# VectorE's low parts of queries and compressed probabilities placed behind those of the transposed probabilities

**Trace summary.** How to read it: one execution, slowest core, us unless ns; L and a number is a source line. 1 busy time by engine, 2 the same in 40 slices (tenths; PEclk the granted TensorE clock), 3 DMA queues, 4 the chain that set the end, 5 groups by cost and what they waited for, 6 DMA issues and landing times.

```text
span 3088.2 us, 52132 instructions
## 1 busy us (share of the span) xinstructions
PE 2898.9 (94%) x19771; PEld 2765.0 (90%) x19771; DVE 1883.2 (61%) x3302; ACT 1114.5 (36%) x2297; POOL 496.9 (16%) x444
## 2 busy tenths in 40 slices
PE   7999999999999999999888888888899999999999
PEld 6999999999999998999777677775698999999999
DVE  6323357766677752467456676674625777666773
ACT  3000123333333331332356555564513333333331
POOL 4112330000000031000254333332233000000000
PEclk9999999999999999999789999998899999999999
DMA  3111111111111113310100000002030111111112
GB/s 119 48 41 48 42 34 49 49 35 46 48 48 48 48 42 104 136 44 31 54 1 1 1 1 1 1 22 83 22 113 31 52 45 48 38 48 48 48 48 79
DMA packets 52738, 142.26 MB, mean 46 GB/s; under 512 B 8618, under 2 KB 23850, under 8 KB 51242
## 3 DMA queue, kind: packets, MB, share of 16 engines
q1 hardware_dynamic: 52586, 140.22, 13.1%
HBM read 125.53 MB, written 18.73 MB: 47 GB/s over the span
## 4 chain that ended last, share of the span: by engine, by line
PE 72%; DVE 15%; ACT 6%; issue 5%; POOL 1%; DMA 1%; SPq 0%; DVEq 0%; ACTq 0%; POOLq 0%
PE acc L121 40%; PE acc L454 7%; PE acc L896 7%; DVE x L700 3%; PE acc L1520 3%; PE aux L1579 3%; PE aux L454 3%; PE acc L473 2%; ACT p L1705 2%; DVE nmax L1996 2%; DVE pt_l L1647 2%; ACT pt_h L1654 1%; DVE clo L684 1%; PE acc L1485 1%; POOL p L1776 1%
## 5 line engine op out<-in xcount | busy, mean ns | idle before, releaser
L121 PE MATMUL acc<-mhi,whi 128*128 128x364 f32 x1536 | 342.8, 332 | 10.8 <-DVE mlo L187 10.8
L121 PE MATMUL acc<-mhi,wlo 128*128 128x364 f32 x1536 | 340.4, 330 | 0.0
L121 PE MATMUL acc<-mlo,whi 128*128 128x364 f32 x1536 | 340.1, 330 | 0.0
L121 PEld LDWEIGHTS acc<-mhi,whi 128*128 128x128 f32 x1536 | 268.1, 189 | 12.7 <-issue 10.2
L103 ACT ACTIVATE whi<-raw 128x1024 fp32r<-128x1024 f32 x112 | 117.9, 1053 | 428.1 <-PE acc L121 400.9
L121 PEld LDWEIGHTS acc<-mlo,whi 128*128 128x128 f32 x1536 | 268.6, 189 | 0.0
L121 PEld LDWEIGHTS acc<-mhi,wlo 128*128 128x128 f32 x1536 | 268.3, 189 | 0.0
L1776 POOL TENSOR_SCALAR p<-p,coef,gates 128x640 f32<-128x640 f32 (+7 forms) x256 | 199.7, 787 | 380.1 <-DVE coef L1942 379.4
L454 PE MATMUL acc<-bh,chi 128*128 128x272 f32 x1176 | 246.8, 291 | 9.5 <-DVE x L700 9.5
L454 PE MATMUL acc<-bl,chi 128*128 128x272 f32 x1176 | 242.9, 288 | 0.0
L454 PE MATMUL acc<-bh,clo 128*128 128x272 f32 x1176 | 242.7, 288 | 0.0
(11 more groups left out here) (261 smaller groups left out, 6535.2 us busy)
## 6 DMA issues: line engine op xcount, KB each, us to landing
raw<-in_w_units_dram SPq DMA_DIRECT2D x168, 512.0 KB, 3.2
rraw<-in_w_rows_dram SPq DMA_DIRECT2D x9, 1024.0 KB, 5.2
x<-in_xT_dram SPq DMA_DIRECT2D x8, 546.0 KB, 8.3
x_spill<-x SPq DMA_DIRECT2D x1, 4368.0 KB, 16.4
x<-x_spill SPq DMA_DIRECT2D x8, 546.0 KB, 4.4
out_yT_dram<-x SPq DMA_DIRECT2D x8, 546.0 KB
cc<-in_cmp_pool_dram SPq DMA_DIRECT2D x16, 256.0 KB, 2.8
out_s_win_dram<-in_cache_win_dram SPq DMA_DIRECT2D x1, 3968.0 KB
```

The source lines that it names most:

```text
L121: ins = pe.matmul(st.acc[:, 3 * m_set + n, 0:PIECE], w[:, slot, c:c + P], h[:, k, n * PIECE:(n + 1) * PIECE], start=(k == 0 and n_pass == ...
```

**Timings so far.**

| what | before |
|---|---|
| median of 3 runs | 3087.53 us (3085.63 to 3090.74) |
| the profiled execution's own time | 3089.98 us |
| its span | 3088.2 us |
| PE busy | 2898.9 us (94%) |
| DVE busy | 1883.2 us (61%) |
| ACT busy | 1114.5 us (36%) |
| POOL busy | 496.9 us (16%) |
| granted TensorE clock, mean | 0.972 |

**Task.**

```python
def chunk(args):                                        # 128 queries
    s_c = jnp.einsum('bqgrd,bngd->bqgrn', qc, kc) * scale   # compressed keys
    p_c = masked_softmax(s_c, m_c)
    o_c = jnp.einsum('bqgrn,bngd->bqgrd', p_c, vc)
    imp = p_c.sum(axis=3)
    ...                                                 # blocks chosen by imp
    top_v, top_i = lax.top_k(imp, k_sel)
    ...
    p_s = masked_softmax(s_s, m_s[:, :, :, None, :])    # selected blocks
    o_s = jnp.einsum('bqgrk,bgqkd->bqgrd', p_s, vg)
    ...
    p_w = masked_softmax(s_w, m_w)                      # window
    o_w = jnp.einsum('bqgrk,bkgd->bqgrd', p_w, wr[:, :, 1])
    return gc[..., 0:1] * o_c + gc[..., 1:2] * o_s + gc[..., 2:3] * o_w
```

**Modification.** The low parts of queries (`qb`) and of compressed probabilities (`pct`) are made at the end of VectorE's work on the step, behind `pt_low`, where they stood ahead of it. The bodies of the branches are moved to functions of their own; what they wait for and signal is as before. The order of the other engines is unchanged.

```diff
+    def query_low(n, i, half):
+
+        hs = slice(8 * half, 8 * half + 8)
+        dve.wait_ge(st.q_hi, 2 * i + half + 1)
+        dve.tensor_tensor(st.qb[:, i % 2, hs, :], st.sets[n % 2].rearrange("p (h t) -> p h t", t=P),
+                          st.qa[:, i % 2, hs, :].bitcast(F32), ALU.subtract).then_inc(st.set_free[n % 2], 1)
+
+    def compressed_low(n, i):
+
+        dve.wait_ge(st.pct_hi, i + 1)
+        dve.tensor_tensor(st.pct[:, i, :, 1, :], st.sets[n % 2][:, 0:512].rearrange("p (g t) -> p g t", g=NKV),
+                          st.pct[:, i, :, 0, :].bitcast(F32), ALU.subtract).then_inc(st.set_free[n % 2], 1)
...
         if plan.unit_at(n - 1):
             coefficients(plan.unit_at(n - 1))
-        if n < len(plan.items):
...
-            if kind == "qt" and i < 8:
...
-            if kind == "pct" and i < 8:
...
-            if kind == "cmp":
...
-            elif kind in ("u", "su"):
...
+        it = plan.items[n] if n < len(plan.items) else (None, None)
+        if it[0] == "cmp":
+            with_mask(n, it[1])
+        elif it[0] in ("u", "su"):
+            maximum(n, it)
         if plan.unit_at(n - 2):
             pt_low(dve, st, plan, plan.unit_at(n - 2))
+        if it[0] == "qt" and it[1] < 8:
+            query_low(n, it[1], it[2])
+        elif it[0] == "pct" and it[1] < 8:
+            compressed_low(n, it[1])
         for key in plan.finish.get(n, []):
```

More of the change, by code:

```diff
@@ L1942, in coefficients, with with_mask, maximum @@
         dve.reciprocal(coef, st.sums[:, un % 4, 0:nh]).then_inc(st.coef_step, 1)
+    def query_low(n, i, half):
[7 more added lines that the diff above has]
+                          st.pct[:, i, :, 0, :].bitcast(F32), ALU.subtract).then_inc(st.set_free[n % 2], 1)
+    def with_mask(n, i):
+        rows, nk = ROWS[i], 32 if i < 8 else 64
+        s = st.sets[n % 2][0:rows, 0:NH * nk].rearrange("p (h k) -> p h k", h=NH)
+        pc = st.pc[0:rows, 0:NH * nk].rearrange("p (h k) -> p h k", h=NH)
+        former = {7: 6, S_TILE: 7}.get(i, i - 1)
+        dve.wait_ge(st.s_ready, n + 1)
+        if former >= 0:
+            dve.wait_ge(st.s_ready, plan.index[("pct", former)] + 1)
+        add = (st.cadd_p[:, i, :] if i < 8 else st.cadd_s[0:rows, :]).unsqueeze(1).to_broadcast([rows, NH, nk])
+        dve.tensor_tensor(pc, s, add, ALU.add).then_inc(st.set_free[n % 2], 1)
+        taken(st, dve, n)
+        dve.tensor_reduce(st.cmax[0:rows, :], pc, AX.X, ALU.max).then_inc(st.c_max, 1)
+    def maximum(n, it):
+        un, nh = plan.unit[it], plan.n_heads(it)
+        s = st.sets[n % 2]
+        dve.wait_ge(st.s_ready, n + 1)
+        if it[0] == "su":
+            dve.tensor_tensor(s[:, PAST:PAST + 8], s[:, PAST:PAST + 8], st.smask[:, :], ALU.add).then_inc(
+                st.su_masked, 1)
+            dve.wait_ge(st.su_masked, 2 * it[1] + it[2] + 1)
+        w, stride = Plan.width(it)
+        offset = plan.parts(it)[1]
+        if nh == 1:
+            scores = s[:, offset:offset + w].unsqueeze(1)
+        else:
+            scores = s[:, 0:nh * stride].rearrange("p (h k) -> p h k", h=nh)[:, :, 0:w]
+        dve.tensor_reduce(st.nmax[:, un % 4, 0:nh], scores, AX.X, ALU.max, negate=True).then_inc(st.max_ready, 1)
     due = {}
@@ L1956, in dve_attention @@
             coefficients(plan.unit_at(n - 1))
-        if n < len(plan.items):
[L1958 to L1963, removed]
-            if kind == "qt" and i < 8:
[L1965 to L1968, removed]
-            if kind == "pct" and i < 8:
-                dve.wait_ge(st.pct_hi, i + 1)
-                dve.tensor_tensor(st.pct[:, i, :, 1, :], s[:, 0:512].rearrange("p (g t) -> p g t", g=NKV),
-                                  st.pct[:, i, :, 0, :].bitcast(F32), ALU.subtract).then_inc(free, 1)
-            if kind == "cmp":
[L1974 to L1983, removed]
-            elif kind in ("u", "su"):
[L1985 to L1997, removed]
```

**Effect.** About level: a run takes 0.3% less time than it did.

The changed kernel takes 3083.98 us (median of 12 runs, 3075.48 to 3090.83), the kernel before 3090.35 us in the same series (12 runs, 3085.63 to 3100.75). The ratio is 0.997, with a 95% interval of 0.9956 to 0.9984: faster by 9.3 us, between 4.9 and 13.6 us. The two medians differ by 6.4 us, inside that interval. Times of one kernel spread by 15 us here, so the ratio is the result and not the difference of two single times; on the 3087.53 us quoted ahead of the prediction it gives 3078.3 us. The profiled execution took 3079.0 us, its span is 3077.2 us at a mean granted clock of 0.972.

What follows compares the result with a forecast made beforehand. No engine was taken as full; tiles pass between TensorE, ScalarE and VectorE, whose waits count. Gains of 10.5 us (tiles 4 to 6) and 1.5 us (tiles 0 to 3), less 1 us, took 3087.5 to 3076.5 us, range 3071 to 3083.

Steps and rivals of the forecast that it cites:

- Which wait ends last: Tile 6: TensorE idles 2.85 us for low parts that VectorE makes only after the query copy and a 1.23 us subtraction.
- The size in tiles 4 to 6: Both TensorE idle stretches, 2.85 and 0.64 us in tile 6, nearly vanish: 3.5 us per tile, 10.5 us in all.
- such a loss: Some 1 us of the 12.0 us gain may be lost where freed time runs into the softmax chain.
- Tiles 0 to 3: Query tiles 0 to 3, one place each, have shorter waits and were given 1.5 us in all.
- The other side: Query and compressed low parts end up to 1.15 us later in ten places, delaying score buffers: near 3099 us; chance slower 0.03.

**Why the prediction was right, and where its sum was not.**

The main cause of the gain is that TensorE no longer stands still for the low parts of the transposed probabilities behind query items. Its waits before the products with the values in tiles 4 to 6 fell from 9.2 us to 2.0 us. The stretch around the compressed and query items, from the coefficients ahead of the compressed item to the score maximum behind the second query item, fell from 13.9, 14.2 and 14.8 us to 9.8, 10.2 and 10.5 us in these tiles. With the queries' low parts alone moved it took 10.6, 11.0 and 11.3 us. With the new order in tiles 4 to 6 alone the kernel was faster by a ratio of 0.9956, at least as much as the whole change (0.997).

- **Which wait ends last.** The prediction said that TensorE waits for the low parts, which VectorE makes only after the query's subtraction. Right. With the new order of the subtractions, but VectorE still waiting for ScalarE's copy first, the next score maximum came only 0.6 us earlier in tile 6, and the stretch was still 2.9 us shorter, some 1.5 us of it by the clock, because the products started earlier.
- **The size in tiles 4 to 6.** The prediction took the two idle times of TensorE in tile 6, 2.85 and 0.64 us, as gained nearly whole, 3.5 us per tile. The observed 4.0 to 4.2 us is near that, but it is made of other terms. Of the 3.49 us of idle time 1.14 us remained: 0.43 us still before the products, and 0.71 us of a new wait for the softmax before the next scores. The prediction had named such a loss, but gave it 1 us in all. What made up for it was a term that it lacked, the clock. That the two errors nearly cancel, and the size per tile came near, is luck. At full clock throughout, the stretch of tile 6 took 12.42 us with the compressed part alone moved, and 10.51 us with both: the query part is worth 1.9 us there. The compressed part is worth another 0.8 us (11.34 us with the query part alone, against 10.51 us), 2.7 us together. No trace of the kernel before kept full clock in this stretch; an estimate from these figures is 12.42 + 0.83 = 13.25 us. The trace with the wait for the copy kept took 11.87 us, 1.4 us less, so about half of the 2.7 us is the order of the subtractions and half the work done inside the wait.
- **The clock.** What is left in tiles 5 and 6, 1.4 us (3.99 us in all, less 1.77 us for the query part and 0.82 us for the compressed part) and 1.5 us (4.24 - 1.91 - 0.83), is put down to TensorE's clock. In two traces of the kernel before, the granted clock fell from 2.4 to 1.2 GHz near the end of the wait before the products or shortly behind it in all six cases, and the transposes that follow took 1.91 us instead of 1.04 us in tile 6. In four traces with that wait at 1.6 us or less it fell there in none of 12 cases. The Trainium skill ("TensorE: Matmul & The Clock Gate", Part 1) says that "the default state is throttled, and activity releases the throttle", and that the monitor runs freely, so that the same kernel meets it in different phases. The traces agree with the second: the same 2.85 us wait was followed by full clock in one trace (12.42 us) and by 1.2 GHz in another (14.01 us). With the first they agree at this wait, but it does not account for every fall: in the compressed scores of tile 5 the clock fell in all eight traces, with no wait of TensorE in the 4 us before. What makes it fall there is not shown.
- **What is given back.** In this pair of traces some of the local gain is lost a little later: in tile 4 the changed kernel was ahead by 7.9 us and then by 5.5 us, where its clock fell from 1776 to 1785 us (granted 0.72, 0.50 and 0.65) and that of the kernel before, at the same work, did not. In total the local stretches of tiles 4 to 6 are 12.3 us shorter, and the longer run that holds them, between the mask additions of the compressed scores made in tiles 3 and 6, 9.6 us (290.87 to 281.30 us), where the prediction's term was 10.5 us. This loss does not recur in another pair: in the second trace of the kernel before the clock fell at that work too, and from it to the kernel with the new order in tiles 4 to 6 alone the local stretches are 10.7 us shorter and the longer run 11.0 us (292.51 to 281.51 us).
- **Tiles 0 to 3.** The prediction gave them 1.5 us. Around their places the traces show 0.6 us in tile 0, 1.1 us in tile 1, 0.2 and 0.3 us in tiles 2 and 3, 2.3 us in sum, of which some in tile 1 is clock. With tiles 4 to 6 alone changed, the whole time does not show them missing, so this term is not confirmed.
- **The other side.** The prediction's case for a slower kernel, that score buffers freed later would hold TensorE up, did not come about. TensorE's waits for query low parts before scores fell from 1.7 to 0.2 us, since the query's low half starts right behind its copy as the low parts are done by then.
- **The total.** Predicted 11 us less, measured 9.3 us less (4.9 to 13.6 us). In the traces the changed kernel is ahead by 13.9 us before the sample units and by 12.1 us at the end of attention, and the spans differ by 11.0 us: the differences in between arise in stretches whose work is unchanged.
- **Left open.** Moving the compressed part alone made the whole kernel faster by ratios of 0.9967 and 0.997, as much as the whole change, while its traces save 3.7 us in the tiles where it matters. A copy of the unchanged kernel gave 0.9989 against itself, which covers a part of the rest. On average, its two traces against the two of the kernel before, the remainder lies ahead of tile 4 (3.1 us, of which 0.5 us in the places of the change) and behind the mask addition of the samples' compressed scores (4.3 us), where the same work took from 999.9 to 1011.4 us over eight traces; no run tells chance from a cause there. The ratios of the five kernels with a new order lie between 0.9956 and 0.9977, and each interval excludes 1. Whole times thus say that each version is faster, though the interval of the one with the wait kept (0.9966 to 0.9988) overlaps that of the copy (0.9973 to 1.0004), and only the traces tell how the gain divides.

**What to carry to other kernels.**

In an engine's queue, put first the work that another engine waits for and that is ready, and behind it the work whose input is still being made: here a 1.15 us subtraction stood behind a 2.34 us wait and another 1.2 us of work that nobody needed so soon. Compare what each result releases: the low parts released 14 products at once, the query's low half a score buffer and an operand that were both needed later. When a wait of TensorE is removed, count the clock behind it as a term, look for the next wait that takes its place, and judge parts of a change by local stretches when whole times spread by more than the parts are worth.

**What was not expected of the hardware.**

A wait of TensorE of 2.85 to 2.93 us came with a stretch at 1.2 GHz in 10 of 12 cases. For the kernel with the compressed part alone moved the same stretch took 14.01 us with it and 12.42 us without in tile 6 (1.6 us), 14.01 and 11.94 us in tile 5 (2.1 us). With the wait at 1.44 us in tile 6, its order alone changed, TensorE stayed at 2.4 GHz there in all three tiles. The clock also makes traces of one kernel differ: between the mask additions of tiles 3 and 6 the two traces with the compressed part alone moved differ by 3.8 us (286.08 and 289.84 us), with TensorE's waits before the products nearly equal (8.9 and 9.3 us). And the clock fell where TensorE had no wait in the 4 us before: around the compressed scores of tile 4 in six of eight traces, of tile 5 in all eight.
